# One Silu per tile, one block of turned forget sums and coefficients made a step ahead, in a two-layer hybrid decoder trunk

## What was changed

- `z` is put through Silu tile by tile on ScalarE, right behind the projection's last four copies, instead of in one instruction after the transposes. The gating of `y` waits for all four.
- `c_src` holds 32 columns for each of the four heads, so that the forget sums of all heads are one 128-column block: two transposed blocks instead of five, and `c_k` has one row band for each head. The scores take their 32 rows of `c_q` and `c_k`. GpSimd clears less. `c_src` moves into the region of `w_raw`.
- VectorE fills `a_src` and `c_src` after the second head's takes instead of before the first.
- The reciprocals and gate products of a group are made in `prepare`, one step ahead of `finalize`; the two partial products of the sparse heads go to two halves of `y_t`.
- The attention groups use PSUM banks 7 and 6 in swapped order, and only group 1 waits for the scan's gated `y`.

```diff
-NCR = 2 * NF + 2
+NCR = 32
...
-    c_k, d2 = place("c_k", [P, NF, SEQ], F32R, at=d1)
+
+    c_k, d15 = place("c_k", [P, SEQ], F32R, at=d1)
+    c_src, d2 = place("c_src", [P, NT, 2, NF, NCR], at=d15)
...
-            nc.gpsimd.memset(c_src[:, :, 0, 2 * NF:NCR], 1.0)
...
-            link(nc.gpsimd.memset(c_src[:, :, 1:1 + NF, 0:2 * NF], 0.0))
-            for h in range(NF):
-                for at in (h, NF + h):
-                    nc.gpsimd.memset(c_src[:, :, 1 + h, at:at + 1], 1.0)
-            nc.gpsimd.memset(c_q[:].bitcast(F32), 0.0)
             pool.wait_ge(w_lo_done, NW_IN)
-            nc.gpsimd.memset(c_k[:].bitcast(F32), 0.0)
+            link(nc.gpsimd.memset(c_src[:], 0.0))
+            nc.gpsimd.memset(c_src[:, :, 0, :, 2:4], 1.0)
+            nc.gpsimd.memset(c_src[:, :, 1, :, 0:2], 1.0)
...
-            for n in range(1 + NF):
-                one_transpose(lambda b: [(b[0:NCR, tile[t]], c_src[:, t, n, :], P) for t in range(NT)])
+            for n in range(2):
+                one_transpose(lambda b: [(b[:, tile[t]], c_src[:, t, n].rearrange("p h r -> p (h r)"), P)
+                                         for t in range(NT)])
             for sem_, count in read_by[-4:]:
                 pe.wait_ge(sem_, count)
...
-                    mm(b[:, 0:n], c_q[:, tile[i]], c_k[:, h, 0:n], start=False, stop=False)
+                    rows = slice(h * NCR, (h + 1) * NCR)
+                    mm(b[:, 0:n], c_q[rows, tile[i]], c_k[rows, 0:n], start=False, stop=False)
...
-                if g < 2 and u == first_of[g]:
+                if g == 1 and u == first_of[g]:
                     pe.wait_ge(y_gated, NT)
...
-                    last = mm(bank[6 + g % 2][:, place_:place_ + HD], probT[:, u % 2, tile[j]],
+                    last = mm(bank[7 - g % 2][:, place_:place_ + HD], probT[:, u % 2, tile[j]],
...
+                    if j == NW_IN - 1:
+                        act.wait_ge(proj_out, u + 1)
+                        fn(proj[:, m, z_col], proj[:, m, z_col], ACT.Silu).then_inc(z_ready, 1)
...
-            take(c_q[0:NCR], NCR)
-            for h in range(NF):
-                take(c_k[0:NCR, h, :], NCR)
-
-            act.wait_ge(proj_out, len(units))
-            fn(proj[:, :, z_col], proj[:, :, z_col], ACT.Silu).then_inc(z_ready, 1)
+            take(c_q[:], P)
+            take(c_k[:], P)
...
+                if h != 1:
+                    continue
+                dve.wait_ge(decays_ready, 1)
+                dve.wait_ge(c_set, 1)
...
+                copy(c_src[:, :, 0, :, 0], c_h)
+                tt(c_src[:, :, 0, :, 1], c_t[:], c_h, ALU.subtract)
+                ts(c_src[:, :, 1, :, 2], c_h, -1.0, None, ALU.mult)
+                tt(c_src[:, :, 1, :, 3], c_h, c_t[:], ALU.subtract).then_inc(c_ready, 1)
...
+            def prepare(g):
 
                 i = g % NT
-                dve.wait_ge(o_done, last_of[g] + 1)
-                b = bank[6 + g % 2]
-
-                def heads_of(ap):
-                    return ap.rearrange("p (h d) -> p h d", h=NQ)
+                dve.wait_ge(exp_done, last_of[g] + 1)
                 if g < NT:
                     link(ts(coef[:, :, 0], sum_f[:, i, :], TINY, None, ALU.max))
                     link(nc.vector.reciprocal(coef[:, :, 0], coef[:, :, 0]))
+                else:
+                    link(ts(coef[:], sum_n[:, i], TINY, None, ALU.max))
+                    link(nc.vector.reciprocal(coef[:], coef[:]))
+                    link(tt(coef[:], coef[:], gate_e[:, i, :].rearrange("p (h b) -> p h b", b=3), ALU.mult))
...
-                    link(tt(heads_of(o_part[:]), heads_of(b[:, 0:256]), bc(coef[:, :, 1].unsqueeze(2), NQ, HD), ALU.mult))
-                    link(tt(o_acc[:], o_acc[:], o_part[:], ALU.add))
-                    link(tt(heads_of(o_part[:]), heads_of(b[:, 256:512]), bc(coef[:, :, 2].unsqueeze(2), NQ, HD), ALU.mult))
-                    last = tt(XH[:, i, 0:256], o_acc[:], o_part[:], ALU.add)
+                    parts = [y_t[:, half * 256:half * 256 + 256] for half in range(2)]
+                    for half in range(2):
+                        ins = tt(heads_of(parts[half]), heads_of(b[:, half * 256:half * 256 + 256]),
+                                 bc(coef[:, :, 1 + half].unsqueeze(2), NQ, HD), ALU.mult)
+                    dve.wait_ge(far_read, 2 + i)
+                    link(ins)
+                    link(tt(o_acc[:], o_acc[:], parts[0], ALU.add))
+                    last = tt(XH[:, i, 0:256], o_acc[:], parts[1], ALU.add)
...
                 for g in range(2 * NT):
+                    if u == last_of[g] + 3:
+                        prepare(g)
                     if u == last_of[g] + 4:
                         finalize(g)
```

More of the change, by code:

```diff
@@ L262, in build_program @@
     c_q, b11 = place("c_q", [P, SEQ], F32R, at=b10)
-    c_src, b12 = place("c_src", [P, NT, 1 + NF, NCR], at=b11)
+    b12 = b11
     a_src, b13 = place("a_src", [P, NT // 2, 2, 2, HD], at=b12)
@@ L2071, in _ @@
             last.then_inc(nsa_ready, 1)
[L2074 to L2086, removed]
             n_take = [NT + 1]
@@ L2105, in _ @@
                 take_lo(kl_f[:, h, :], kh_f[:, h, :], cols[:, R_KF:R_KF + 1], True)
+                if h != 1:
+                    continue
+                dve.wait_ge(decays_ready, 1)
+                dve.wait_ge(c_set, 1)
+                c_h = c_hi[:].bitcast(F32)
+                a_h, a_t = (t_[:].rearrange("p (a b) h -> p a b h", a=2) for t_ in (a_hi.bitcast(F32), acs))
+                total(head_row[:], ident[:].rearrange("p (j h) -> p h j", h=NS), AX.X, ALU.add)
+                copy(a_src[:, :, 0, :, 0:NS], a_h)
+                tt(a_src[:, :, 0, :, NS:2 * NS], a_t, a_h, ALU.subtract)
+                ts(a_src[:, :, 1, :, 2 * NS:3 * NS], a_h, -1.0, None, ALU.mult)
+                tt(a_src[:, :, 1, :, 3 * NS:4 * NS], a_h, a_t, ALU.subtract)
+                copy(c_src[:, :, 0, :, 0], c_h)
+                tt(c_src[:, :, 0, :, 1], c_t[:], c_h, ALU.subtract)
+                ts(c_src[:, :, 1, :, 2], c_h, -1.0, None, ALU.mult)
+                tt(c_src[:, :, 1, :, 3], c_h, c_t[:], ALU.subtract).then_inc(c_ready, 1)
             for h in range(6):
@@ L2183, in _ @@
                     link(tt(y_t[:], bank[6][:], xs_d[c % 2][:], ALU.add))
-                dve.wait_ge(z_ready, 1)
+                dve.wait_ge(z_ready, NT)
                 tt(XH[:, c, 256:768], y_t[:], proj[:, c, z_col], ALU.mult).then_inc(y_gated, 1)
@@ L2187, in _, with heads_of @@
             mean(ss_y[:], 512, y_ms)
+            def heads_of(ap):
+                return ap.rearrange("p (h d) -> p h d", h=NQ)
+            def prepare(g):
+                i = g % NT
+                dve.wait_ge(exp_done, last_of[g] + 1)
+                if g < NT:
+                    link(ts(coef[:, :, 0], sum_f[:, i, :], TINY, None, ALU.max))
+                    link(nc.vector.reciprocal(coef[:, :, 0], coef[:, :, 0]))
+                else:
+                    link(ts(coef[:], sum_n[:, i], TINY, None, ALU.max))
+                    link(nc.vector.reciprocal(coef[:], coef[:]))
+                    link(tt(coef[:], coef[:], gate_e[:, i, :].rearrange("p (h b) -> p h b", b=3), ALU.mult))
             def finalize(g):
@@ L2192, in finalize @@
                 dve.wait_ge(o_done, last_of[g] + 1)
-                b = bank[6 + g % 2]
-                def heads_of(ap):
-                    return ap.rearrange("p (h d) -> p h d", h=NQ)
+                b = bank[7 - g % 2]
                 if g < NT:
-                    link(ts(coef[:, :, 0], sum_f[:, i, :], TINY, None, ALU.max))
-                    link(nc.vector.reciprocal(coef[:, :, 0], coef[:, :, 0]))
                     last = tt(heads_of(XH[:, i, 768:1024]), heads_of(b[:, 0:256]), bc(coef[:, :, 0].unsqueeze(2), NF, HD),
@@ L2203, in finalize @@
                     dve.wait_ge(c_out, i + 1)
-                    link(ts(coef[:], sum_n[:, i], TINY, None, ALU.max))
-                    link(nc.vector.reciprocal(coef[:], coef[:]))
-                    link(tt(coef[:], coef[:], gate_e[:, i, :].rearrange("p (h b) -> p h b", b=3), ALU.mult))
                     tt(heads_of(o_acc[:]), heads_of(bank[4][:, 0:256]), bc(coef[:, :, 0].unsqueeze(2), NQ, HD), ALU.mult
                        ).then_inc(far_read, 1)
-                    link(tt(heads_of(o_part[:]), heads_of(b[:, 0:256]), bc(coef[:, :, 1].unsqueeze(2), NQ, HD), ALU.mult))
-                    link(tt(o_acc[:], o_acc[:], o_part[:], ALU.add))
-                    link(tt(heads_of(o_part[:]), heads_of(b[:, 256:512]), bc(coef[:, :, 2].unsqueeze(2), NQ, HD), ALU.mult))
-                    last = tt(XH[:, i, 0:256], o_acc[:], o_part[:], ALU.add)
+                    parts = [y_t[:, half * 256:half * 256 + 256] for half in range(2)]
[6 more added lines that the diff above has]
+                    last = tt(XH[:, i, 0:256], o_acc[:], parts[1], ALU.add)
                 last.then_inc(o_read, 1)
```

## The program it belongs to

```python
h = rms_norm(x, attn_norm[layer])
proj = h @ w_in[layer]
(q_n, kv_n, g_n, z, xbc, dt_raw, q_f, k_f, v_f, f_f) = jnp.split(proj, split_pts, axis=-1)
o_nsa = nsa_mixer(...)   # 4 heads: compressed + selected + window attention, gated by sigmoid
o_ssd = ssd_mixer(...)   # 8 heads: chunked scan, then y * silu(z), then rms_norm
o_fox = fox_mixer(...)   # 4 heads, below
x = x + jnp.concatenate([o_nsa, o_ssd, o_fox], axis=-1) @ w_out[layer]
# fox_mixer
log_f = jax.nn.log_sigmoid(f_logit + f_bias)
c = jnp.cumsum(log_f, axis=1).transpose(0, 2, 1)
logits = (jnp.einsum('bqhd,bkhd->bhqk', qb, k) * scale + cq[..., None] - c[:, :, None, :])
p = masked_softmax(logits, s_idx[None, :] <= t[:, None])
return jnp.einsum('bhqk,bkhd->bqhd', p.astype(v.dtype), v)
```

## Baseline

| | before |
|---|---|
| median time | 2229.88 us |
| profiled execution, time | 2228.99 us |
| profiled execution, span | 2227.2 us |
| granted TensorE clock, mean | 0.96 |
| TensorE busy | 2070.3 us (93%) |
| VectorE busy | 1319.9 us (59%) |
| ScalarE busy | 1087.8 us (49%) |
| GpSimd busy | 193.8 us (9%) |
| chain that ended last | TensorE 76%, VectorE 9%, issue 5%, DMA 5%, ScalarE 4%, GpSimd 1% |

### Its profile

The page is one execution under the profiler, slowest core; times in us unless marked ns, Lnnn a source line. Parts: engine busy times, 40 slices in busy tenths (PEclk is TensorE's granted clock), DMA queues, the critical chain, the costliest instruction groups (busy, mean ns, idle before and its releaser), DMA issues.

```text
span 2227.2 us, 30652 instructions
## 1 busy us (share of the span) xinstructions
PE 2070.3 (93%) x10830; PEld 1735.8 (78%) x10831; DVE 1319.9 (59%) x1458; ACT 1087.8 (49%) x1245; POOL 193.8 (9%) x204
## 2 busy tenths in 40 slices
PE   6988988999999798898779999999999999999996
PEld 5986887888888698677768788787878878788785
DVE  4445555454544363655478665788865587655654
ACT  3443534344444343443347654677654576545543
POOL 2121000000000003100220100101000000000000
PEclk9997999999999899888979999999999999999998
DMA  8220028655754622003269865799985498755752
GB/s 184 71 67 1 2 76 301 228 171 168 232 183 160 103 88 50 17 1 128 100 224 383 305 214 193 250 385 342 337 298 190 145 381 323 265 188 174 272 188 68
DMA packets 234503, 415.30 MB, mean 186 GB/s; under 512 B 30564, under 2 KB 114608, under 8 KB 234416
## 3 DMA queue, kind: packets, MB, share of 16 engines
q1 hardware_dynamic: 229168, 403.63, 53.5%
q0 software_dynamic: 5248, 10.54, 2.1%
HBM read 402.24 MB, written 16.87 MB: 188 GB/s over the span
## 4 chain that ended last, share of the span: by engine, by line
PE 76%; DVE 9%; issue 5%; DMA 5%; ACT 4%; POOL 1%; DVEq 0%; ACTq 0%; SPq 0%; POOLq 0%
PE bank L944 18%; PE bank L945 18%; PE bank L946 18%; DMA b_e_w<-in_moe_w_dram 5%; PE bank L1391 3%; PE bank L1392 3%; PE bank L1150 2%; DVE b_e_w_lo L2486 2%; PE bank L1415 2%; PE bank L1416 2%; PE bank L1139 1%; DVE b_e_w_lo L2492 1%; ACT b_e_w_hi L1824 1%; PE bank L1060 1%; PE bank L1130 1%
## 5 line engine op out<-in xcount | busy, mean ns | idle before, releaser
L2486 DVE TENSOR_TENSOR b_e_w_lo<-b_e_w,b_e_w_hi 128x2048 fp32r<-128x2048 f32 (+1 forms) x194 | 406.0, 2108 | 86.4 <-ACT b_e_w_hi L1824 85.9
L1824 ACT ACTIVATE b_e_w_hi<-b_e_w 128x2048 fp32r<-128x2048 f32 (+1 forms) x192 | 339.0, 1770 | 107.4 <-PE bank L946 69.7
L944 PE MATMUL bank<-b_e_w_hi,b_e_xT 128*128 128x512 f32 (+1 forms) x768 | 292.7, 381 | 11.4 <-DVE b_e_part L2521 8.6
L946 PE MATMUL bank<-b_e_w_hi,b_e_xT 128*128 128x512 f32 (+1 forms) x768 | 288.4, 376 | 0.0
L945 PE MATMUL bank<-b_e_w_lo,b_e_xT 128*128 128x512 f32 (+1 forms) x768 | 288.1, 375 | 0.0
L2492 DVE TENSOR_TENSOR b_e_w_lo<-b_e_w,b_e_w_hi 128x2048 fp32r<-128x2048 f32 (+1 forms) x96 | 202.4, 2108 | 47.3 <-ACT b_e_w_hi L1830 47.2
L1830 ACT ACTIVATE b_e_w_hi<-b_e_w 128x2048 fp32r<-128x2048 f32 (+1 forms) x96 | 170.4, 1775 | 82.9 <-PE bank L946 62.5
L944 PE MATMUL bank<-b_w_hi,b_hT_hi 128*128 128x256 f32 (+2 forms) x576 | 180.8, 314 | 3.1 <-DVE b_hT_lo L1948 3.1
L944 PEld LDWEIGHTS bank<-b_e_w_hi,b_e_xT 128*128 128x128 f32 x768 | 146.4, 191 | 45.1 <-issue 10.4
L945 PE MATMUL bank<-b_w_lo,b_hT_hi 128*128 128x256 f32 (+2 forms) x576 | 181.0, 314 | 0.0
L946 PE MATMUL bank<-b_w_hi,b_hT_lo 128*128 128x256 f32 (+2 forms) x576 | 180.2, 313 | 0.0
(11 more groups left out here) (430 smaller groups left out, 3968.5 us busy)
## 6 DMA issues: line engine op xcount, KB each, us to landing
b_e_w<-in_moe_w_dram SPq DMA_DIRECT2D x244, 1024.0 KB, 7.8
b_f_w<-in_ffn_w_dram SPq DMA_DIRECT2D x88, 512.0 KB, 5.1
b_e_w<-in_moe_w_dram SPq DMA_DIRECT2D x48, 512.0 KB, 4.1
b_f_w<-in_ffn_w_dram SPq DMA_DIRECT2D x22, 1024.0 KB, 4.9
b_w_raw<-in_w_in_dram SPq DMA_DIRECT2D x6, 1552.0 KB, 6.7
b_wo_raw<-in_w_out_dram SPq DMA_DIRECT2D x8, 1024.0 KB, 7.6
b_w_raw<-in_w_in_dram SPq DMA_DIRECT2D x4, 1560.0 KB, 15.8
b_w_raw<-in_w_in_dram SPq DMA_DIRECT2D x4, 1536.0 KB, 8.9
```

The lines of the kernel that those rows point to most:

```text
L944: mm(dst, ah, bh, start=start, stop=False)
L946: return mm(dst, al, bh, start=False, stop=stop)
L1824: fn(e_w13_hi[:, q, :, 0:w], e_w13[:, q, :, 0:w], ACT.Copy).then_inc(f_hi, 1)
L2486: tt(e_w13_lo[:, q, :, 0:w], e_w13[:, q, :, 0:w], e_w13_hi[:, q, :, 0:w].bitcast(F32), ALU.subtract).then_inc(f_lo, 1)
```

## A guess before measuring

The prediction took a relay of three engines through four PSUM banks as the bound. It summed 3.4 - 0.2 - 0.3 + 1.5 + 0.2 = 4.6 us a layer, 9.2 us for two: 2220.7 us, range 2215.5 to 2225.5.

## Measured

The kernel now needs 1.2% more time.

The changed kernel takes 2256.86 us (median of 4 runs, 2255.60 to 2257.04) against 2229.37 us for the kernel before: 1.0123 times as long, interval 1.0105 to 1.0142. It is 27 us slower, where I had forecast 9 us faster.

The account below looks back on a forecast made before the run.

Parts of the forecast that it names:

- strongest way to the other side: Coefficients' small operations and followers of the delayed projection copies stretch every group, adding 1 us a layer: 2232 us; slower 0.04.
- The transposes: Before the scan: two blocks instead of five let its differences start when the products end, about 3.4 us earlier a layer.
- The later filling of the sources: Filling after the second head takes nothing off VectorE; waiting for ScalarE's first copy gives back some 0.2 us a layer.
- The Silu: Moving z's Silu off ScalarE's later stretch is worth little; its last tile adds perhaps 0.3 us a layer behind the projection.
- the banks: Swapped PSUM banks of the attention groups: a gain of 0.2 us a layer.
- the coefficients: Taken from between the last turned probabilities and a finalized group's first product: a gain of 1.5 us a layer.

## Looking back

### Why the prediction was wrong

The prediction was 2220.7 us (2215.5 to 2225.5), with a chance of 0.04 for slower; measured were 2256.86 us.

**The main cause.** The change turns the forget sums of four heads as one block, and so each forget matmul contracts over its head's 32 partitions instead of over all 128. With that matmul over all 128 rows again, and everything else of the change kept, the kernel took 2213.75 us, 0.995 times the kernel before, instead of 1.0123 times. With nothing but the 32-row slice put into the kernel before, it went from 2225.01 to 2277.11 us. The number of rows accounts for the whole reversal, about 39 us: from 27.5 us above the kernel before to 11.3 us below it, each against runs of the kernel before made beside it.

**How it costs.** Two ways show in the traces. Each such matmul takes more room between its full neighbours, counted from the start of the one before to the start of the one behind. At the lower clock that is 1.07 us instead of 0.64 us with 384 keys, 0.86 instead of 0.43 us with 256 and 0.75 instead of 0.43 us with 128; at the upper clock it is 0.46 instead of 0.22 us with 128. Of the 16 forgetting steps of a layer, two run at the upper clock and two more have 128 keys. With the 512-key steps taken like those of 384, this is 2 x 0.24 + 2 x 0.32 + 12 x 0.43 = 6.3 us a layer, an estimate of some 13 us in all. And the clock: in both kernels it falls to 1.2 GHz right behind the first two scores, but the kernel before is back at 2.4 GHz after about 222 us, the changed one only at 265 us, and the stretch from 215 to 300 us is granted 0.71 instead of 0.94. The rest of the 39 us, some 26 us by the same estimate, goes there. The Trainium skill (TensorE: Matmul & The Clock Gate, Part 1) says that there are these two levels and that activity releases the lower one. The two levels agree with the trace; that TensorE is recorded busy, 5.00 of 5.00 us, is here not enough for the release.

**The step that failed.** The prediction listed what the block removes (twelve transposes and a copy) and never priced what it alters. The forget matmul in the scores has no term in its sum, although the diff cuts the operands to `c_q[rows, ...]`. In the kernel before only ten rows held anything, but the slice had all 128, and the profile has it as `128*128`. In place of nothing, the 32 rows cost about 39 us. The prediction's strongest way to the other side, small operations of VectorE stretching every group, was the wrong one too, and gave 2232 us.

**The transposes: right, and there.** I expected the scan to start 3.4 us earlier a layer, less 0.2 us for the filling and 0.3 us for the Silu. In layer 0 it starts 4.6 us earlier, 170.58 instead of 175.21 us; counted from the table load ahead of it, 4.2 us in layer 0 and 3.1 us in layer 1. The layers differ in the kernel before: from the transposes behind the products to the start of the scan it took 3.49 us at the lower clock in layer 0, and 2.33 us at the upper clock in layer 1. Run against each other at full rows, two blocks and five differ by 5.3 us in all, 2.7 us a layer, with three more small copies on the side of the two.

**The later filling of the sources: the sign was wrong.** I said that it takes nothing off VectorE and gives back some 0.2 us. The nine small operations that fill `a_src` and `c_src` ran from 152.47 to 155.97 us in the kernel before, three of them at 0.88 to 1.03 us each; behind the second head's takes they run from 157.55 to 158.64 us, the eight fills in 0.18 to 0.19 us each. The products of the sums start at 168.04 us instead of 169.18 us. Counted from ScalarE's table load, that is 17.71 instead of 18.47 us, a gain of some 0.8 us.

**The Silu, the banks and the coefficients: too small together.** I gave them 1.4 us a layer together, and 1.2 us with the 0.2 us lost to the filling. The change without its forget block took 2219.08 us against 2225.01 us, 3.0 us a layer, the filling among it. Of the coefficients, the traces show one price: in the last group of layer 0 the first product starts 0.12 us after the matmuls end instead of 0.77 us. How the 3.0 us split among the four, and whether each of them gains, was not measured. The whole change at full rows gained 11 us against the 9.2 us of my sum.

**What stays open.** That the partial rows keep the clock down is shown; why they do is not. Leaving the forget matmul out lets the clock return at about 224 us, in one execution, so it is not the missing work of a full one. 64 rows do as 32 do: 2277.06 and 2277.11 us. A zero 32-row matmul added behind each full one costs 38 us in the median, but from 27 to 59 us in four executions, and its own time is an estimated 11 to 24 us of that; the profiled one of 2272.40 us had the clock low some 24 us longer in layer 0. And the clock of the changed kernel stays low for 23 us after the last forget matmul of layer 0, in sparse steps that the kernel before ran at the upper clock. Whether it is the wait around such a matmul or the way that the chip counts it, and what holds the clock down behind it, no run here separates.

### What to carry to other kernels

When an edit narrows a matmul's contraction, even where the dropped rows were zeros, price the matmul's new form and its neighbours' starts, not only what the narrower layout saves elsewhere; in this chain of full-row matmuls the zeros were the cheaper way (0.995 times the kernel before, against 1.0123 times). Wherever a stretch enters at the lower TensorE clock, ask of each change what it puts into that stretch, and read the granted clock of it first when a result is off by a per cent. A packed layout can be kept, as the kernel of 2213.75 us does: turn the heads in one block and spread the bands into a zeroed full-height tile by small copies.

### What the runs showed of the hardware

- A 32-row float32 matmul between full-row ones puts 0.32 us (128 columns) to 0.43 us (256 and 384 columns) more between its neighbours' starts than a 128-row one at the lower clock, and 0.24 us at the upper clock (128 columns). Its own recorded time with 384 columns at the lower clock is 0.69 against 0.52 us. 32 and 64 rows cost the same (medians 631 and 633 ns, both kernels at 2277 us). The Trainium skill (TensorE: Matmul & The Clock Gate, Why this matters for your kernels) says of a single such matmul "K=32 single mm = same time as K=128". Between full neighbours this case measures otherwise, and the measurement decides.
- TensorE can be recorded busy for 57 us on end at 1.2 GHz: from 208 to 265 us in the changed kernel. The kernel before was at that level for some 17 us in this phase, from about 204 to 222 us, with two waits in it.
- The last 23 us of those 57 hold no partial forget matmul; the same sparse steps ran at 2.4 GHz in the kernel before.
- VectorE's operations on 128 x 16 and 128 x 32 elements took 0.88 to 1.03 us in three cases while GpSimd multiplied tiles (152.57 to 155.77 us in the kernel before), and 0.18 to 0.19 us after it had ended in the changed kernel. The other five in the same stretch took 0.16 to 0.18 us; each of the three slow ones ended within 0.05 us of the end of one GpSimd multiply. That GpSimd is the reason was read from the timelines and not tried.
